# Group sums of the modulation vector over partitions: block transposes and row sums on VectorE, then four matmuls with 32 weight columns

**Profile.** How to read it: one execution, slowest core, us unless ns; L and a number is a source line. 1 busy time by engine, 2 the same in 40 slices (tenths; PEclk the granted TensorE clock), 3 DMA queues, 4 the chain that set the end, 5 groups by cost and what they waited for, 6 DMA issues and landing times.

```text
span 1674.4 us, 33812 instructions
## 1 busy us (share of the span) xinstructions
PE 1642.8 (98%) x13658; PEld 1610.3 (96%) x13658; DVE 1144.9 (68%) x1446; ACT 800.8 (48%) x970; POOL 162.9 (10%) x181
## 2 busy tenths in 40 slices
PE   5999999999999999999999999999999999999999
PEld 5999998999999999999999999999999989999999
DVE  6866779677866657665696776656666577776653
ACT  3544345354544545444464554445444465564442
POOL 0000114500000000000062200000000034200000
PEclk7899999999999999999999999999999999999999
DMA  9998897655766477665743466568665653356653
GB/s 313 299 283 250 255 316 233 201 165 158 207 176 186 139 197 204 184 173 165 230 132 101 127 179 194 150 178 217 189 182 150 202 171 127 115 163 180 181 156 112
DMA packets 500833, 315.60 MB, mean 188 GB/s; under 512 B 14159, under 2 KB 489018, under 8 KB 500730
## 3 DMA queue, kind: packets, MB, share of 16 engines
q1 hardware_dynamic: 491460, 282.35, 59.1%
q0 software_dynamic: 8288, 30.15, 5.1%
q10 hardware_dynamic: 982, 1.64, 0.3%
HBM read 313.04 MB, written 1.05 MB: 188 GB/s over the span
## 4 chain that ended last, share of the span: by engine, by line
PE 86%; DVE 7%; ACT 2%; DMA 2%; SPq 1%; issue 1%; ACTq 0%; DVEq 0%
PE accs L1661 23%; PE accs L1663 23%; PE accs L1662 23%; DVE wlo L1006 1%; PE wide L1701 1%; PE wide L1699 1%; PE accs L1701 1%; PE accs L1699 1%; DMA in_turn<-in_w_ada 1%; PE wide L1700 1%; PE wide L1902 1%; PE accs L1700 1%; DVE wlo L1015 1%; PE accs L1755 1%; PE accs L1756 1%
## 5 line engine op out<-in xcount | busy, mean ns | idle before, releaser
L1661 PE MATMUL accs<-uhi_shift,whi 128*128 128x256 f32 x2304 | 652.3, 283 | 5.9 <-DVE ulo L1055 5.0
L1663 PE MATMUL accs<-uhi_shift,wlo 128*128 128x256 f32 x2304 | 646.8, 281 | 0.0
L1662 PE MATMUL accs<-ulo,whi 128*128 128x256 f32 x2304 | 644.6, 280 | 0.0
L700 ACT CAST whi<-raw 128x2048 fp32r<-128x2048 f32 (+2 forms) x294 | 499.7, 1703 | 104.7 <-PE accs L1663 67.2
L1006 DVE TENSOR_TENSOR wlo<-raw,whi 128x2048 fp32r<-128x2048 f32 (+2 forms) x251 | 501.1, 2004 | 4.1 <-ACT gat L938 3.1
L1661 PEld LDWEIGHTS accs<-uhi_shift,whi 128*128 128x128 f32 x2304 | 435.1, 189 | 10.3 <-issue 5.8
L1662 PEld LDWEIGHTS accs<-ulo,whi 128*128 128x128 f32 x2304 | 435.8, 189 | 1.2 <-issue 1.2
L1663 PEld LDWEIGHTS accs<-uhi_shift,wlo 128*128 128x128 f32 x2304 | 434.9, 189 | 0.0
L1661 PE MATMUL accs<-hhi,whi 128*128 128x256 f32 x1120 | 318.3, 284 | 0.4 <-DVE hlo L1026 0.4
L1663 PE MATMUL accs<-hhi,wlo 128*128 128x256 f32 x1120 | 317.5, 283 | 0.0
L1662 PE MATMUL accs<-hlo,whi 128*128 128x256 f32 x1088 | 308.5, 284 | 0.0
(11 more groups left out here) (342 smaller groups left out, 2216.2 us busy)
## 6 DMA issues: line engine op xcount, KB each, us to landing
raw<-in_ffn_w_in SPq DMA_DIRECT2D x176, 512.0 KB, 5.1
in_turn<-in_w_ada POOLq DMA_DIRECT2D x56, 512.0 KB, 5.7
raw<-in_w_mix_in SPq DMA_DIRECT2D x52, 512.0 KB, 4.7
raw<-in_ffn_w_out SPq DMA_DIRECT2D x64, 384.0 KB, 3.6
raw<-in_w_ff_gate SPq DMA_DIRECT2D x44, 512.0 KB, 4.2
raw<-in_w_ff_up SPq DMA_DIRECT2D x44, 512.0 KB, 5.6
raw<-in_w_in SPq DMA_DIRECT2D x40, 512.0 KB, 5.0
raw<-in_ffn_w_out SPq DMA_DIRECT2D x64, 320.0 KB, 4.0
```

The source lines that it names most:

```text
L700: nc.scalar.copy(whi[:, n % RING, 0:cols], raw[:, n % RING, 0:cols]).then_inc(hi_ready, 1)
L1661: mm(dst, wh, xh, start=first, stop=False)
L1662: mm(dst, wh, xl, start=False, stop=False)
L1663: return mm(dst, wl, xh, start=False, stop=last)
```

**Old kernel.**

| | us |
|---|---|
| median of 3 runs | 1674.56 (1674.4 to 1676.1) |
| the profiled execution's own time | 1676.05 |
| its span, first to last instruction | 1674.4 |
| PE busy | 1642.8 |
| DVE busy | 1144.9 |
| ACT busy | 800.8 |
| POOL busy | 162.9 |

**Computes.**

```
c_act = silu(c)                                   # c: 1 x 1024
mod = c_act @ w_ada[l] + b_ada[l]                 # w_ada: 1024 x 9216
sh1, sc1, g1, sh2, sc2, g2, sh3, sc3, g3 = split(mod, 9)
u = modulate(rmsnorm(h, norm_ff1), sh1, sc1)
h = h + 0.5 * g1 * swiglu(u, ...)                 # first half block
u = modulate(rmsnorm(h, norm_mix), sh2, sc2)
h = h + g2 * token_mixing(u, ...)                 # mixer
u = modulate(rmsnorm(h, norm_ff2), sh3, sc3)
h = h + 0.5 * g3 * swiglu(u, ...)
```

**Modification.** The sum over partitions is split in two. DVE transposes the 128 x 1024 tile of partial sums in blocks of 32 x 32 and adds up rows of 32, so that each partition holds 32 sums, each over one quadrant of 32 partitions. PE then adds the four quadrants: four matmuls with 32 weight columns each (`quadrants`, the sum of four 128 x 32 pieces of the identity) and 8 columns streaming, each into 32 partitions of `ps_mod`. The transposed tile goes to `toe` (groups 0 to 3), `xqk` (groups 4 and 6) or a part of `gat` (group 5). Group 4's steps are moved: its transposing and adding stand in mixer step 0 behind the norm, its PE part at the start of mixer step 3, its `group_take` in step 3. Three small additions at the start make `quadrants`.

```diff
+        quadrants = sb("quadrants", [P, 32])
+        in_block = sb("in_block", [P, KD, 4])
...
+        pieces_turned = [toe[:].rearrange("p a t -> p (a t)")] * 4 + [
+            xqk[:].rearrange("p a b t -> p (a b t)"), gat[:, 4:8].rearrange("p a t -> p (a t)"),
+            xqk[:].rearrange("p a b t -> p (a b t)")]
...
-                        pool.wait_ge(mod_ready, 2 * (4 + 3))
+                        pool.wait_ge(blocks_added, 2 * (5 + 1))
                         nc.gpsimd.memset(intra[:], 0.0).then_inc(intra_clear, 1)
...
                 if k == 0:
-                    if g:
+                    if g and g != 5:
                         group_take(g - 1, it)
...
                 ins.then_inc(ada_step, 1)
+                if k == KD - 1 and g != 4:
+                    blocks_add(g, it)
+
+            def blocks_add(g, it=0):
+
+                dve.wait_ge(ada_step, it * RING + (g + 1) * KD)
+                dve.wait_ge(blocks_added, it + 2 * (g + 1))
+                if g == 3:
+
+                    dve.wait_ge(toe_out, 16)
+                nc.vector.transpose(pieces_turned[g], piece_sums[g]).then_inc(blocks_turned, 2)
+                dve.wait_ge(blocks_turned, it + 2 * (g + 1))
+                nc.vector.reduce_sum(in_block[:].rearrange("p k c -> p (k c)"),
+                                     pieces_turned[g].rearrange("p (b i) -> p b i", i=32), AX_X).then_inc(blocks_added, 2)
...
                     dve.wait_ge(toe_psum, 1)
+                    dve.wait_ge(blocks_added, 2 * (3 + 1))
...
                         norm("in0", range(4, KD))
+                        blocks_add(4)
                         ada_sum(5 * KD)
                         continue
...
+                    if m == 0 and s == 3:
+                        group_take(4)
                     if m == 0 and s < 2 * KD:
                         ada_sum(5 * KD + s)
...
+            dve.sem_inc(blocks_added, 2)
...
+            link(nc.vector.tensor_tensor(quadrants[:], ident[:, 0:32], ident[:, 32:64], ALU.add))
+            link(nc.vector.tensor_tensor(quadrants[:], quadrants[:], ident[:, 64:96], ALU.add))
+            link(nc.vector.tensor_tensor(quadrants[:], quadrants[:], ident[:, 96:128], ALU.add))
...
-            def mod_vector(sums):
-
-                for j in range(KD):
-                    ins = mm(ps_mod[:, j:j + 1], sums[:, j * P:(j + 1) * P], ones[:, 0:1], start=True, stop=True)
-                ins.then_inc(mod_ready, 2)
...
             def group_sum(g, it=0):
 
-                pe.wait_ge(ada_step, it * RING + (g + 1) * KD)
-                mod_vector(piece_sums[g])
+                pe.wait_ge(blocks_added, it + 2 * (g + 2))
+                for c in range(4):
+                    ins = mm(ps_mod[32 * c:32 * c + 32, 0:KD], quadrants[:], in_block[:, :, c], start=True, stop=True)
+                ins.then_inc(mod_ready, 2)
...
-                    if m == 0 and s in (9, 17):
+                    if m == 0 and s in (3, 9, 17):
                         group_sum(4 + s // 8)
...
                         ins.then_inc(pe_glr, 1)
-                        group_sum(4)
```

More of the change, by code:

```diff
@@ L325, in build @@
         ada_step = sem("ada_step")
+        blocks_turned, blocks_added = sem("blocks_turned"), sem("blocks_added")
         mod_ready = sem("mod_ready")
```

**Outcome.** New time over old: 1.0035, so close to no change.

The changed kernel took 1680.88 us (median of 6 runs; one of 4355.79 us was disturbed and is left out of the ratios, and without it the median is 1680.59), the kernel before 1674.48 in the same session: a ratio of 1.0035, 95% interval 1.0024 to 1.0046. In a second session it was 1.0028 (1.0017 to 1.0038). The forecast was 1676.8 us, +0.13%, inside a range up to 1682.5; the range held, but the kernel is slower by more than 0.2%, to which the prediction gave a chance of 0.42, against 0.43 for no change. The profiled execution took 1680.59 us, 4.5 more than that of before.

The account below looks back on a forecast made before the run. PE was taken as the bound: busy 98% of the span, 86% of the chain. Terms 0 + 0 + 2.3 + 1.6 - 1.34 - 1.5 + 1.1 = +2.2 us gave 1678.2 profiled, 1676.8 on the median; range 1670.5 to 1682.5.

Parts of the forecast that it names:

- The pair on VectorE, D = 2.5: DVE's transpose and row sum in each group, with two waits on itself: 2.5 us, bounds 1.5 and 3.6.
- The new sum on PE, 0.45: Four small matmuls per group on PE take 0.45 us in place of 1.79, bounds 0.24 and 1.25.
- the rival with the old pitch: Each small matmul costs its old pitch, 1.25 us a group: +4; shares chance 0.10 with a slower transpose.
- Groups 0 and 1, 0 each: PE waits 1.35 us for DVE at each of these sums, which eats the gain: 0.
- Groups 2 and 3, +2.3: Down phase: DVE's delay of 1.35 us runs through the transfers to group 3, then D again: +2.3 us.
- Group 4, +1.6: Mixer steps 0 to 3: DVE's chain gets 0.8 shorter and 2.5 longer, less 0.1: PE waits for `wlo`, +1.6 us.
- Group 5, -1.34: The blocks are ready at 311.2, before PE asks at 311.75, so the full gain of 1.34 us.
- the stretch at 315 us: Half clock from 315 to 318 us, behind group 5's old sum, expected to go with the new sum: -1.5 us.
- Group 6, +1.1: PE asks just after the last piece ends, waits for DVE's pair and is through later: +1.1 us.
- half clock in new places: Sign that the forecast is wrong: the profile after shows the granted clock at half where it was not before.
- the waits cost the clock: Rival: PE's new waits bring half-clock stretches, 1.5 us each; two, and that at 315 us staying: +6.7, 1681.3 us; chance 0.22.
- the base: Forecast for the median set 1.5 us lower, as the kernel before's median, 1674.56, lay that far below its profiled execution.

Follow-up runs that it names:

- before_again: The kernel before run and profiled once more, nothing edited; ratio 1.000 against the kernel before.
- dve_beside: Against the changed kernel: PE sums the old way at the old seven places, DVE still transposes and adds, PE not waiting for it; 1678.58 us, ratio 1.0019.
- g5_columns: The changed kernel with 16 useless one-column instructions of the old form on PE ahead of group 5's sum; 1681.68 us, ratio 1.0046.
- after: The changed kernel itself, in its first profile; median 1680.88 us, ratio 1.0035, profiled execution 1680.59 us.
- after_again: The changed kernel run and profiled once more, nothing edited; 1680.22 us.
- late_requests: The changed kernel with PE asking for groups 0 and 1 one up step later and group 6 one mixer step later; 1672.0 us, ratio 0.9985.
- old_234: The changed kernel with groups 2, 3 and 4 summed as in the kernel before, group 4 again in mixer step 0; 1674.56 us, ratio 0.9996.
- busy_waits: The changed kernel with 20 useless matmuls on PE ahead of group 4's and of group 6's sum, filling its waits; 1676.49 us, ratio 1.0011.
- g5_full: The changed kernel with 15 useless matmuls of 256 streaming columns on PE ahead of group 5's sum; 1681.1 us, ratio 1.0039.
- busy_waits_3: As busy_waits, plus 12 useless matmuls on PE ahead of group 2's and of group 3's sum; 1677.12 us, ratio 1.0012.

**Why the prediction came out as it did.**

Point by point, by its terms:

- **The pair on VectorE, D = 2.5.** 1.25 + 1.22 with gaps of 0.19 and 0.10: 2.8 us from the last addition to PE. Right within 0.3; the gaps behind DVE's own semaphores are 0.1 to 0.2, not 0.04. The estimate of 1.6 us from the Trainium skill, "VectorE: DVE Perf Modes", The three transpose paths, was 0.35 too long; no row shows the fixed part of 0.13 us that it was worked out with.
- **The new sum on PE, 0.45.** By the gain where nobody waits (1.41 to 1.45 at groups 0 and 1, 1.56 at group 6, of 1.79) it costs 0.23 to 0.38. The drain that the Trainium skill, "TensorEngine Tiling (Array Packing)", Key Properties, speaks of is at most that: the next matmul but one comes 0.22 behind its forerunner where 0.12 is usual. The +4 of the rival with the old pitch adds up to 4.8, 0.8 in each of six groups; nothing else rests on it.
- **Groups 0 and 1, 0 each.** +0.06 and +0.13, wait 1.44 us as against 1.35.
- **Groups 2 and 3, +2.3.** +1.96 in the changed kernel's first profile, then -0.57 at the end of the down phase, which I had not foreseen (before_again moves by +0.70 there with nothing edited, so part of it is chance). The size was near, the way was not: I had let VectorE's delay run through the transfers, and in dve_beside that delay costs next to nothing in the down phase, where PE does not ask.
- **Group 4, +1.6.** +1.55 in every kernel that keeps it. PE's wait for `wlo` was 2.84 as against 3.
- **Group 5, -1.34.** -3.13 less one stretch, 1.51, is -1.62. The second term, -1.5 for the stretch at 315 us, came out in size and was wrong in its reason: that stretch was missing in every other profile, with the old sum (before_again, dve_beside) and with the new. The prediction read too much into the rows at 315 us: in g5_columns such small matmuls stand there with full clock.
- **Group 6, +1.1.** +1.08 where PE was kept busy.

These are the mechanics, 0.19 + 1.96 - 0.57 + 1.55 - 1.62 + 1.08 = +2.6 us. At equal granted clock the runs say the same: 1679.0 against 1676.9 us at 0.989, 1680.5 against 1678.4 at 0.988 (changed kernel of the second session: 2 and 4 runs; the mean clock is given to 0.001, 1.7 us, so this is rough).

The step that failed is the sum's treatment of the clock: it let the stretch at 315 us go, the one at 216 stay, and no other come. What came is what the prediction had named as a sign of being wrong, half clock in new places. The rival "the waits cost the clock" (0.22) was the true one, at near its own price of 1.5 a stretch: 1.55 behind group 6, 2.00 behind group 4. That its forecast of 1681.3 lies 0.4 from the median (0.7 without the disturbed run) is partly luck: it let the stretch at 315 us stay, which went, and this undoes the double subtraction told of below; its mechanics were 1.1 us too dear (3.7 against 2.6) and its clock 0.55 too cheap.

In the seven profiles that keep waits of 2.6 to 3.1 us of PE (after, after_again, late_requests, old_234, busy_waits, g5_columns, g5_full) a half-clock stretch begins at 15 of 16 such waits, from 0.9 us before the wait ends to 1.7 us after; in the same profiles 1 of the 18 waits of 1.4 to 1.5 us has one. Six of the 16 lie at group 3, where a stretch comes without a long wait as well; of the ten others nine have one, and of four such waits filled with work (busy_waits, busy_waits_3) none. Between 1.5 and 2.6 us there are three waits: 1.67 and 2.15 have one, 1.75 (before_again, 255 us) has none. I had weighed the rival's row wrongly: half clock behind a wait of 2.64 us at 40 us I put down to the start, though it had the very length of the waits that I had worked out for groups 3, 4 and 6. The Trainium skill, "TensorE: Matmul & The Clock Gate", Part 1, halves the clock for want of activity; busy_waits agrees.

Then the base. In the sum for the median I took 1.5 us off because the profiled execution of before lay that far over the median. The runs by granted clock make it likely that this was a chance stretch which the profiled execution had and the median run had not; no median run was profiled, so it is argued and not shown. But I had counted the stretch at 315 us as a gain already, and so took the same 1.5 us off twice. Of the changed kernel the profiled execution is itself the median of the five undisturbed runs. In the profile 1678.2 was forecast and 1680.6 measured, 3.55 of clock less 1.1 in the other terms; with the 1.5 of the base this is the way from 1676.8 to 1680.6, and the last 0.3 to 1680.9 are the disturbed run in the median.

**What to carry to other kernels.**

Work that moves from the bound engine to one with idle time pays only where the bound engine asks later than the other can deliver: look up for each instance when it asks, and move the request before you move the work (here 1672.0 for 1680.9 us by the request alone, and 1667 with groups 2 to 4 undone as well). Price a new wait of TensorE like those here, 2.6 us and longer, at its length plus a half-clock stretch, 1.5 to 2.0 us, or give the engine something to do in it (busy_waits). Where the limit lies no run here shows. Before a term is taken from a low clock in one profile, look whether a second profile of the same kernel has it.

**What the runs showed of the hardware.**

- Half-clock stretches of some 3.4 us, or twice that, come and go at several places with nothing edited. The spread of the runs of one kernel goes mostly with them: 1672.2 to 1678.4 us on average as the mean granted clock falls from 0.992 to 0.988, while at one value of the clock the runs still lie up to 4 us apart.
- A block transpose of 128 x 1024 in fp32 takes 1.25 us on VectorE, where a copy took 1.22.
- 16 fp32 instructions of one column and 15 matmuls of 256 columns are equal for TensorE's time (1.90 and 1.97 us), and neither lowered the clock in the one profile of each.
